# Hybrid conv/attention backbone: the order of loads, transposes and waits in the opening

**Profile.** The page is one execution under the profiler, slowest core; times in us unless marked ns, Lnnn a source line. Parts: engine busy times, 40 slices in busy tenths (PEclk is TensorE's granted clock), DMA queues, the critical chain, the costliest instruction groups (busy, mean ns, idle before and its releaser), DMA issues.

```text
span 1250.2 us, 15676 instructions
## 1 busy us (share of the span) xinstructions
PE 1187.9 (95%) x6088; PEld 961.4 (77%) x6088; DVE 806.2 (64%) x917; ACT 585.4 (47%) x657; POOL 31.8 (3%) x64
## 2 busy tenths in 40 slices
PE   3899989999999999999999988989999999999997
PEld 2577656786888888888877876878888888888885
DVE  2746467536555544232236776668888989889997
ACT  3523248424321211222224447557676766767762
POOL 0000000000111100000000000000000000000000
PEclk8899999799999999999998999979999999999999
DMA  9764610283555453223231340539989989989981
GB/s 367 273 236 168 235 34 2 82 309 115 202 201 201 173 197 97 76 97 101 101 101 57 112 136 1 223 132 353 346 328 338 363 323 341 372 300 353 366 332 37
DMA packets 95688, 255.71 MB, mean 205 GB/s; under 512 B 6351, under 2 KB 55687, under 8 KB 91527
## 3 DMA queue, kind: packets, MB, share of 16 engines
q1 hardware_dynamic: 86224, 212.77, 47.3%
q0 software_dynamic: 8064, 41.95, 8.8%
q10 hardware_dynamic: 1334, 0.13, 0.1%
HBM read 253.77 MB, written 1.05 MB: 204 GB/s over the span
## 4 chain that ended last, share of the span: by engine, by line
PE 84%; DVE 8%; ACT 3%; issue 2%; DMA 1%; ACTq 0%; DVEq 0%
PE ps L312 24%; PE ps L314 24%; PE ps L313 24%; PE ps L1383 1%; PE ps L899 1%; DMA router<-in_moe_router_dram 1%; PE ps L846 1%; DVE wl L283 1%; PE ps L446 1%; PE ps L916 1%; DVE mwl L1367 1%; PE ps L660 1%; DVE mx L970 1%; PE ps L1421 1%; DVE tmp L706 1%
## 5 line engine op out<-in xcount | busy, mean ns | idle before, releaser
L1367 DVE TENSOR_TENSOR mwl<-mraw,mwh 128x2816 fp32r<-128x2816 f32 (+1 forms) x96 | 294.6, 3087 | 32.8 <-ACT mwh L1360 32.7
L312 PE MATMUL ps<-xh,wh 128*128 128x512 f32 (+1 forms) x768 | 284.1, 370 | 10.4 <-DVE xl L711 6.7
L314 PE MATMUL ps<-xh,wl 128*128 128x512 f32 (+1 forms) x768 | 280.1, 365 | 0.0
L313 PE MATMUL ps<-xl,wh 128*128 128x512 f32 (+1 forms) x768 | 280.1, 365 | 0.0
L1360 ACT ACTIVATE mwh<-mraw 128x2816 fp32r<-128x2816 f32 (+1 forms) x96 | 245.7, 2561 | 71.6 <-PE ps L314 71.6
L283 DVE TENSOR_TENSOR wl<-raw,wh 128x2048 fp32r<-128x2048 f32 x59 | 135.1, 2290 | 180.8 <-ACT wh L277 180.7
L312 PEld LDWEIGHTS ps<-xh,wh 128*128 128x128 f32 x768 | 146.4, 191 | 43.4 <-issue 16.0
L314 PEld LDWEIGHTS ps<-xh,wl 128*128 128x128 f32 x768 | 146.1, 190 | 22.9
L313 PEld LDWEIGHTS ps<-xl,wh 128*128 128x128 f32 x768 | 146.4, 191 | 22.4 <-issue 0.2
L277 ACT ACTIVATE wh<-raw 128x2048 fp32r<-128x2048 f32 x59 | 112.5, 1907 | 92.2 <-PE ps L314 92.2
L312 PE MATMUL ps<-mwh,xg_h 128*128 128x512 f32 (+1 forms) x384 | 144.9, 377 | 1.6 <-DVE hg L1612 1.6
(11 more groups left out here) (253 smaller groups left out, 1346.4 us busy)
## 6 DMA issues: line engine op xcount, KB each, us to landing
mraw<-in_moe_w_dram SPq DMA_DIRECT2D x128, 704.0 KB, 6.5
raw<-in_ffn_w_dram SPq DMA_DIRECT2D x33, 1024.0 KB, 5.4
mraw<-in_moe_w_dram SPq DMA_DIRECT2D x24, 1024.0 KB, 6.2
mraw<-in_moe_w_dram SPq DMA_DIRECT2D x40, 512.0 KB, 7.4
strip_w<-in_w_ada_dram POOLq DMA_DIRECT2D x19, 1024.0 KB, 6.8
raw<-in_w_in_dram SPq DMA_DIRECT2D x18, 1024.0 KB, 5.3
ada<-in_w_ada_dram POOLq DMA_DIRECT2D x32, 512.0 KB, 4.9
raw<-in_w_out_dram SPq DMA_DIRECT2D x8, 1024.0 KB, 5.1
```

The source lines that it names most:

```text
L312: pe.matmul(out_ap, lh, rh, start=first, stop=False)
L313: pe.matmul(out_ap, lh, rl, start=False, stop=False)
L314: return pe.matmul(out_ap, ll, rh, start=False, stop=last)
L1367: dve.tensor_tensor(mwl[:, m_slot(c), 0:n], mraw[:, m_slot(c), 0:n], mwh[:, c % 3, 0:n], ALU.subtract).then_inc(sem("mlo"), 1)
```

**Old kernel.**

| what | value |
|---|---|
| median of 3 runs (lowest to highest) | 1248.87 us (1247.86 to 1252.51) |
| profiled execution, its span | 1252.07 us, 1250.2 us |
| TensorE busy | 1187.9 us (95%) |
| VectorE busy | 806.2 us (64%) |
| ScalarE busy | 585.4 us (47%) |
| TensorE share of the chain that ended last | 84% |
| DMA share, 5 to 35 us | 1.01 to 1.12 in each 5 us |
| granted TensorE clock, 20 to 25, 25 to 30, 30 to 35 us | 0.70, 0.62, 1.00 |
| granted TensorE clock, 40 to 45, 45 to 50, 50 to 55 us | 0.50, 0.91, 1.00 |
| TensorE idle ahead of the parameter transposes (L1834) | 6.42 us, until 23.15 us |
| the first strip of `ada_b` (k = 4), issue to landing | 20.5 us |
| root of the sum on ScalarE (L629) | 0.69 us |
| first product of the input projection (L312) | at 41.85 us |

**Reference program.**

```python
sc = jax.nn.silu(c)[:, None, :]
scc = jax.nn.silu(c_ctx)[None, None, :]
for layer in range(DEPTH):
    sh1, sc1, g1, sh2, sc2, g2 = jnp.split(sc @ w_ada[layer] + b_ada[layer], 6, axis=-1)
    mod_c = jnp.split(scc @ w_ada[layer][:, :n_mod_c * D] + b_ada[layer][:n_mod_c * D], n_mod_c, axis=-1)
    xn = modulate(rmsnorm(h, norm1_g[layer]), sh1, sc1)
    xnc = modulate(rmsnorm(hc, norm1_g[layer]), mod_c[0], mod_c[1])
    bg, cg, hu, q, k, v = mixer_inputs(xn, w_in[layer], q_norm_g[layer], k_norm_g[layer])
    ...   # conv, attention, w_out, gate, residual; then SwiGLU (layer 0) or top-2-of-8 experts (layer 1)
```

**Change tried.** The rows of `c` and `c_ctx` are also loaded by two transfers ahead of all others of ScalarE's queue, and transposed into bank 7 before `x`. `silu` and `cs_wide` follow at once. Strips no longer wait for the parameters. These are transposed into bank 1 after the fifth strip, and `first_sum_pe` moves from behind the fourth strip to behind the sixth. On VectorE `first_sum` goes ahead of the copies of the parameters. The strips' own code, unchanged:

```diff
--- before.py
+++ after.py
@@ -179,6 +179,7 @@
         rows_a, o2 = at("rows_a", o, [P, P])
         rows_b, o2 = at("rows_b", o2, [P, P])
         sink_row, o2 = at("sink_row", o2, [P, DEPTH * HEADS])
+        rows_c, o2 = at("rows_c", o2, [P, P])
         wh, o = at("wh", o, [P, 2, SLOT], F32R)
         wl, o = at("wl", o, [P, 2, SLOT], F32R)
         router_w, o2 = at("router_w", o + D * 4, [P, KT, 32])
@@ -1764,6 +1765,16 @@
             eng.wait_ge(sem("most"), 1)
             return eng.value_load(most[0:1, 0:1], min_val=0, max_val=SEQ) > P
 
+        PARAMS_AT = KT - 4
+
+        def params_pe(pe):
+            pe.wait_ge(sem("params_in"), 14 * 16)
+            pe.transpose(ps[:, 1, 0:V_ROWS], rows_b[0:V_ROWS, :], const[0:V_ROWS, C_ID:C_ID + V_ROWS])
+            n = DEPTH * GROUPS * KT
+            pe.transpose(ps[:, 1, P:P + n], rows_a[0:n, :], const[0:n, C_ID:C_ID + n])
+            pe.matmul(ps[:, 1, 2 * P:2 * P + DEPTH * HEADS], const[0:1, C_ONES:C_ONES + P], sink_row[0:1, :],
+                      start=True, stop=True).then_inc(sem("params_ps"), 1)
+
         block = stack.enter_context(nc.Block())
         PARTS = [(0, PART), (PART, FF_CH)]
 
@@ -1824,24 +1835,25 @@
         @block.tensor
         def _(pe):
             pe.wait_ge(sem("table_in"), 16)
+            pe.wait_ge(sem("c_in"), 32)
+            pe.transpose(ps[:, 7, 0:2 * KT], rows_c[0:2 * KT, :], const[0:2 * KT, C_ID:C_ID + 2 * KT]).then_inc(
+                sem("params_ps"), 1)
             pe.wait_ge(sem("x_in"), 64)
             for k in range(KT):
+                if k == KT - 1:
+                    pe.wait_ge(sem("cs"), 1)
                 for b in range(NBLK):
                     last = pe.transpose(ps[:, k, b * P:(b + 1) * P], xin[:, b, k * P:(k + 1) * P], ident)
                 last.then_inc(sem("x_ps"), 1)
             pe.wait_ge(sem("h_loaded"), KT)
-            pe.wait_ge(sem("params_in"), 14 * 16)
-            pe.transpose(ps[:, 0, 0:V_ROWS], rows_b[0:V_ROWS, :], const[0:V_ROWS, C_ID:C_ID + V_ROWS])
-            n = DEPTH * GROUPS * KT
-            pe.transpose(ps[:, 0, P:P + n], rows_a[0:n, :], const[0:n, C_ID:C_ID + n])
-            pe.matmul(ps[:, 0, 2 * P:2 * P + DEPTH * HEADS], const[0:1, C_ONES:C_ONES + P], sink_row[0:1, :],
-                      start=True, stop=True).then_inc(sem("params_ps"), 1)
-            pe.wait_ge(sem("params_out"), 3)
             pe.wait_ge(sem("cs_wide"), 1)
             for k in range(KT):
                 ada0_pe(pe, k)
-                if k == KT // 2 - 1:
+                if k == PARAMS_AT:
+                    params_pe(pe)
+                if k == KT - 3:
                     first_sum_pe(pe)
+            pe.wait_ge(sem("params_out"), 3)
             strip_cols(pe, 0)
             pe.wait_ge(sem("table_rest"), 16)
             for layer in range(DEPTH):
@@ -1933,6 +1945,8 @@
         @block.scalar
         def _(act):
 
+            act.dma_start(rows_c[0:KT, :], c.rearrange("b (k p) -> (b k) p", p=P)).then_inc(sem("c_in"), 16)
+            act.dma_start(rows_c[KT:2 * KT, :], c_ctx.rearrange("(k p) -> k p", p=P)).then_inc(sem("c_in"), 16)
             for dst, src in (
                 (rows_b[V_C:V_C + KT, :], c.rearrange("b (k p) -> (b k) p", p=P)),
                 (rows_b[V_CC:V_CC + KT, :], c_ctx.rearrange("(k p) -> k p", p=P)),
@@ -1950,16 +1964,16 @@
                 (router[:, :, :], moe_router[0].rearrange("(k p) e -> p k e", p=P)),
             ):
                 act.dma_start(dst, src).then_inc(sem("params_in"), 16)
-            for k in range(0, KT, 2):
-                act.wait_ge(sem("x_ps"), k + 1)
-                act.activation(h[:, k, :], ps[:, k, :], ACT.Copy).then_inc(sem("h_loaded"), 1)
             act.wait_ge(sem("params_ps"), 1)
             act.activation(cs[:, :, :].rearrange("p k s -> p s k"),
-                           ps[:, 0, V_C:V_C + 2 * KT].rearrange("p (s k) -> p s k", s=2), ACT.Silu).then_inc(
+                           ps[:, 7, 0:2 * KT].rearrange("p (s k) -> p s k", s=2), ACT.Silu).then_inc(
                 sem("cs"), 1)
             act.wait_ge(sem("cs"), 1)
             act.wait_ge(sem("cs_zero"), 1)
             act.activation(cs_wide[:, :, 0:2], cs[:, :, :], ACT.Copy).then_inc(sem("cs_wide"), 1)
+            for k in range(0, KT, 2):
+                act.wait_ge(sem("x_ps"), k + 1)
+                act.activation(h[:, k, :], ps[:, k, :], ACT.Copy).then_inc(sem("h_loaded"), 1)
             norm_sq(act, (0, 0))
             root_act(act, (0, 0))
             split_hi(act, 0)
@@ -2040,16 +2054,15 @@
             for k in range(1, KT, 2):
                 dve.wait_ge(sem("x_ps"), k + 1)
                 dve.tensor_copy(h[:, k, :], ps[:, k, :]).then_inc(sem("h_loaded"), 1)
-            dve.wait_ge(sem("params_ps"), 1)
-            dve.wait_ge(sem("cs"), 1)
-            dve.tensor_copy(vec[:, :], ps[:, 0, 0:V_ROWS]).then_inc(sem("params_out"), 1)
-            dve.tensor_copy(b_ada_t[:, :], ps[:, 0, P:P + DEPTH * GROUPS * KT]).then_inc(sem("params_out"), 1)
-            dve.tensor_scalar(nsink[:, :], ps[:, 0, 2 * P:2 * P + DEPTH * HEADS], -1.0, None, ALU.mult).then_inc(
+            first_sum(dve)
+            dve.wait_ge(sem("params_ps"), 2)
+            dve.tensor_copy(vec[:, :], ps[:, 1, 0:V_ROWS]).then_inc(sem("params_out"), 1)
+            dve.tensor_copy(b_ada_t[:, :], ps[:, 1, P:P + DEPTH * GROUPS * KT]).then_inc(sem("params_out"), 1)
+            dve.tensor_scalar(nsink[:, :], ps[:, 1, 2 * P:2 * P + DEPTH * HEADS], -1.0, None, ALU.mult).then_inc(
                 sem("params_out"), 1)
             dve.tensor_copy(ident_b[:, :], ident).then_inc(sem("masks"), 1)
             dve.tensor_copy(mask_b[:, :, :].rearrange("p a b -> p (a b)"), const[:, C_MASK:C_MASK + 2 * P]).then_inc(
                 sem("masks"), 1)
-            first_sum(dve)
             root_dve(dve, (0, 0))
             split_lo(dve, 0)
             dve.wait_ge(sem("table_rest"), 16)
```

**Outcome.** The edit hardly moved the run time (+0.32%).

The changed kernel took 1253.84 us against 1250.43 us of the kernel before, medians of 20 runs each, 3.4 us apart. The ratio is 1.0032 with a 95% interval of 1.002 to 1.0044, or about 4.0 us slower (0.0032 x 1250). It was forecast at 1251.5 us. One execution of the changed kernel, at 1699 us, stands apart from all others, and the ratio leaves it out.

A forecast was written before the change was run, and what follows sets the result against it. The opening was taken as bound by DMA, then VectorE's chain, the rest by TensorE. A later sum, root, reciprocal and split cost about 2.7 us: 1248.87 + 2.7 = 1251.6 us; predicted 1251.5 us, range 1248.2 to 1254.5 us.

The forecast's parts named there:

- The sign and the path: Whole kernel: slower by about 2.7 us, all of it on the path through the opening to the first product.
- The early first strips bring nothing, since the last ones are bound by their transfer: Opening: first four strips run from about 17 us instead of 25 us, but that does not bring the last strips.
- No transfer moves, the fifth and sixth strip are released together near 29.6 us, at the low clock: Opening: both strips start at about 29.6 us, after some 7 us of idle TensorE, with its clock low.
- The other case that the prediction named: Opening: sixth strip lands close behind the fifth at 27.1 us; modulation some 0.6 us earlier, total 1248.3 us.
- The clock rises some 4 us in, so the sum runs in 1.13 us and ends at 34.9 us: TensorE, fifth strip to sum: 1.7, 0.9, about 1.4 and 1.13 us; sum ends at 34.9 against 32.4 us.
- VectorE's chain behind the sum carries the end: After the sum: root 0.69, reciprocal 3.35, split 2.23 us, to 41.3 us; modulation cannot start before, against 38.60 us.
- The last pair of strips is off the path: End of the opening: last pair pushed to about 34.9 us, ends near 36.9 us, transposes ready before VectorE is free.
- The rest of the kernel only shifts: After the first product at 41.85 us: bound by TensorE, so it should only shift.

**Why the prediction was right, and where its sizes were off.**

The prediction said slower by 2.7 us, at 1251.5 us in a range of 1248.2 to 1254.5 us, and within 0.5% with a chance of 90%. Measured were 1253.84 us and a ratio of 1.0032 (1.002 to 1.0044). The sign and the path held, and the loss was put too low: 2.7 us against 3.83 us at the first product. Of the 2.3 us between the forecast time and the measured one, 1.6 us are the base, as the kernel before took 1250.43 us in 20 runs and not the 1248.87 us of the first three. The range would have held any loss up to 5.6 us, so the time alone says little for the mechanism; the traces do.

**The main cause.** The sum of squares now waits in TensorE's queue behind the fifth and sixth strip, which the DMA engines deliver at 29.4 us, and TensorE meets them at half clock after 6.3 us of idleness. The sum ended at 36.26 us instead of 32.43 us, and this 3.83 us came through undiminished: the modulation moved from 38.60 to 42.43 us, the first product from 41.85 to 45.68 us. With the same order and TensorE kept busy by added products, the stretch from the fifth strip to the end of the sum took 3.74 us instead of 6.85 us. So 3.1 us of the 3.83 us are the clock; the other 0.7 us is the later place (worked out: 29.41 + 3.74 = 33.15 us against 32.43 us). In the kernel before, the same move of the sum cost only 0.8 us, because there TensorE came to the sixth strip at full clock. The idle stretch without the late sum, in the changed kernel with the sum put back behind the fourth strip, cost 1.75 us, through the last pair of strips. The change brought both together.

**"The early first strips bring nothing, since the last ones are bound by their transfer": right.** The first four strips were done at 23.1 us instead of 30.6 us, and the DMA engines moved 386 to 426 GB/s in each window from 23 to 35 us, against 384 to 423 GB/s before. The last strips' result was off the path in the kernel before, but close to it: it was turned into columns for VectorE by

```profile
37.30 0.66 PE L479 MATMUL ps<-const,rows 128*128 128x128 f32 x4 [0.72 <-ACT rows L502]
```

and so ready at 37.96 us, 0.64 us ahead of the modulation at 38.60 us. No more than that was to be won by an earlier sum while the last strips stayed where they were. The Trainium skill, in "DMA: Bandwidth & Descriptors", section "Bandwidth", gives 425 GB/s as measured for a 16 MB load and 435 GB/s as the ceiling of the fabric. By that, the opening had next to no bandwidth left to win; the windows here agree, with 417 to 426 GB/s from 23 to 32 us and 386 GB/s in the one behind.

**"No transfer moves, the fifth and sixth strip are released together near 29.6 us, at the low clock": right for this pair**, it started at 29.41 us with a granted clock of 0.50. The other case that the prediction named, the sixth strip close behind the fifth at 27.1 us, did not come. The last strip did move: it took 16.8 us from issue to landing instead of 15.6 us, which the late sum hid.

**"The clock rises some 4 us in, so the sum runs in 1.13 us and ends at 34.9 us": this is the step that was mis-sized.** It was taken from the one rise in the kernel before, after 3.7 us of strips (25.12 to 28.8 us). But there TensorE had begun to work at 23.15 us, with the parameter products, 5.6 us ahead of the rise. In the changed kernel the clock stayed at 0.50 for 6.8 us of work without a gap: from start to start the fifth strip took 1.87 us, the parameters 1.04 us, the sixth strip 1.86 us, and the sum 2.08 us. These terms were put at 1.7, 0.9, 1.4 and 1.13 us, 5.1 us together, and came to 6.85 us. From 29.6 us on, the forecast terms end the sum at 34.7 us and not at 34.9 us, which is 2.3 us later than before and not 2.7 us; so the terms missed by 1.5 us, of which rounding upwards hid 0.4 us. In the kernel with the split ahead of the root it was again about 7 us. The Trainium skill, in "TensorE: Matmul & The Clock Gate", Part 1, says that the number of matmuls at the low clock differs from run to run of one kernel. Taken as a warning not to carry one observed rise to another place, it bears on this step: 3.7 us of strips in one trace and 6.8 us of work in the other. These are two kernels, with one traced execution each, so no run here shows how far the rise differs within one kernel.

**"VectorE's chain behind the sum carries the end": right.** With the split of the first weight chunk taken out from between reciprocal and modulation the modulation started 1.9 us earlier, at 40.55 us, while the sum was no earlier (it ended at 36.52 us).

**"The last pair of strips is off the path": right, with 2.4 us of room** (its columns were ready at 40.04 us, the modulation started at 42.43 us). With the sum put back behind the fourth strip it became the limit at once: it ran at half clock, 3.64 us instead of 1.92 us, VectorE waited 2.28 us for its columns, and only 2.1 us of the 3.83 us came back. The kernel with parameters and sum both early was held by the same pair, with VectorE idle for 6.83 us, and took 1.0019 (0.9998 to 1.004) of the time before.

**"The rest of the kernel only shifts": right.** The shift was 4.0 us at the first later strip (58.8 against 54.8 us) and 4.0 us at the last score reduction of attention (775.1 against 771.1 us). In all seven changed kernels the offset of the first product in the trace (0.8 to 3.8 us of 1250 us) lies within the interval of the timed ratio (1.0007 to 1.0032).

**What to carry to other kernels.**

When the last of a series of transfers ends a stage, ask what starting the work on the first ones earlier can win. Here the 6.4 us wait that was removed gave nothing back, and work done earlier left a hole of 6.3 us in TensorE's work, which cost it the clock. A small product that a long chain on another engine waits for belongs ahead of the first wait on a transfer in an in-order queue, not behind it, even where it seems to be only two places later. When such a chain is mended, look for the second chain close behind: here it let only 2.1 of the 3.83 us come back.

**What the runs showed of the hardware that was not expected.**

- The low clock can outlast 6.8 us of unbroken work on TensorE (29.41 to 36.2 us in the changed kernel), and with the split ahead of root and reciprocal it outlasted 7.3 us (29.67 to 37.0 us). In the kernel before it ended 3.7 us after the strips began and 5.6 us after the first parameter product, with a gap of 0.88 us between the two. In the kernel with seven added products it ended 3.4 us after the third strip began (20.84 to 24.2 us). Which of the work in between (the narrow parameter products or something else) made the difference was not tried.
- The clock fell after short gaps too. In the kernel with seven added products it fell near 20.8 us, at the end of a wait of 2.31 us, and the third and fourth strip took 3.58 us instead of the 1.92 us that they took in the changed kernel. In the kernel with parameters and sum early and added products, a wait of 4.11 us was followed by a last pair that took 2.86 us instead of 1.92 us: the clock fell about 0.9 us into the pair.
- The last strip took 15.6 us from issue to landing in both kernels with the old opening, and 16.7 to 17.3 us in the five with the new one for which the trace gives it by itself, although its transfers are the same and all but two small ones stand in the same order. In the changed kernel the sum hid this; in the two with parameters and sum early it was on the path. Its cause stays open.
- Two executions of nearly the same program differed by 1.5 us in a stage far behind the change, at 817 us, because 16 matmul instructions ran for 3.62 us in one and 2.15 us in the other: in the first the granted clock was 0.50 for all but their last 0.1 us, in the second it was back at 1.00 after 0.4 us. For a change of a few microseconds the place where the shift arises has to be read in the trace, and not from the two spans.
